# Down gathers that lead the up gathers by a growing distance, with the mixing layer and the last gates placed beside the up gathers that remain

**Profiler page.** One profiled execution on the slowest core, in us unless ns is written; L12 is line 12 of the kernel. 1 busy time (PEld: TensorE's weight loads), 2 busy tenths in 40 slices (PEclk: granted clock), 3 DMA queues, 4 the chain that ended last, 5 costly groups with the idle time before them and its releaser, 6 DMA issues.

```text
span 3508.9 us, 30318 instructions
## 1 busy us (share of the span) xinstructions
PE 1967.2 (56%) x9949; PEld 935.6 (27%) x9949; DVE 2017.0 (57%) x4967; ACT 686.0 (20%) x1897; POOL 2069.1 (59%) x2098
## 2 busy tenths in 40 slices
PE   8998996444444444443446984444444444444457
PEld 3554653111221111111212452121211211111212
DVE  1244427666666666665762247666666666666642
ACT  3021223121112111122221022111111112121212
POOL 1313215777677767776773027777677677766660
PEclk9999798676666666666668996666665777667678
DMA  6213147999999999999998259999999999999992
GB/s 230 80 64 108 48 156 271 409 409 409 386 409 409 409 385 409 409 409 401 409 409 306 73 193 391 409 409 409 387 409 409 390 405 409 409 408 409 408 368 83
DMA packets 334191, 1168.08 MB, mean 333 GB/s; under 512 B 36026, under 2 KB 39380, under 8 KB 331732
## 3 DMA queue, kind: packets, MB, share of 16 engines
q0 software_dynamic: 294912, 1073.87, 77.4%
q1 hardware_dynamic: 39124, 92.27, 7.1%
HBM read 1163.92 MB, written 2.10 MB: 332 GB/s over the span
## 4 chain that ended last, share of the span: by engine, by line
DMA 29%; POOL 26%; PE 22%; issue 11%; DVE 5%; ACT 1%; POOLq 0%; DVEq 0%; ACTq 0%
PE banks L689 16%; POOL ring L653 16%; POOL scr L644 10%; DMA ring<-in_expert_v,idx_v 8%; DMA scr<-in_peer_down,idx 7%; DMA ring<-in_peer_up,idx_v 7%; DMA scr<-in_expert_u,idx 6%; PE banks L1044 5%; DVE scr L1894 2%; ACT hT L1211 0%; POOL ring L620 0%; DMA ring<-in_w_mod 0%; DVE const L1748 0%; DVE X L1911 0%; ACT hT L1225 0%
## 5 line engine op out<-in xcount | busy, mean ns | idle before, releaser
L1894 DVE CUSTOM_DVE_ANT_0 scr<-scr,banks 128x1024 f32<-128x1024 f32 x1024 | 1228.8, 1219 | 831.4 <-DMA scr<-in_expert_u,idx 411.4
L1044 PE MATMUL banks<-ring 128*32 128x512 f32 x4096 | 833.6, 956 | 1310.0 <-DMA ring<-in_expert_v,idx_v 654.7
L644 POOL DMA_INDIRECT scr<-in_expert_u,idx x512 | 486.9, 951 | 336.3 <-DVE idx L1870 155.5
L1044 PEld LDWEIGHTS banks<-ring 128*32 128x32 f32 x4096 | 163.8, 147 | 1723.1 <-issue 1704.5
L653 POOL DMA_INDIRECT ring<-in_expert_v,idx_v x512 | 480.4, 938 | 230.4 <-issue 137.2
L644 POOL DMA_INDIRECT scr<-in_peer_down,idx x512 | 487.0, 951 | 216.3 <-issue 136.7
L653 POOL DMA_INDIRECT ring<-in_peer_up,idx_v x512 | 481.2, 940 | 220.4 <-issue 138.9
L689 PE MATMUL banks<-ring,scr 128*128 128x128 f32 (+1 forms) x2112 | 311.9, 313 | 73.9 <-DVE X L1911 65.9
L689 PEld LDWEIGHTS banks<-ring,scr 128*128 128x128 f32 x2112 | 284.9, 217 | 92.4 <-DVE X L1911 66.5
L617 POOL TENSOR_TENSOR ring<-ring,silu 128x4096 f32<-128x4096 f32 x8 | 56.2, 7022 | 312.3 <-DMA ring<-in_w_mod 312.3
L689 PE MATMUL banks<-ring,hT 128*128 128x512 f32 x512 | 224.8, 597 | 1.8 <-DVE hT L1792 1.0
(11 more groups left out here) (211 smaller groups left out, 1959.1 us busy)
## 6 DMA issues: line engine op xcount, KB each, us to landing
ring<-in_w_mod SPq DMA_DIRECT2D x12, 2048.0 KB, 8.6
ring<-in_w_in SPq DMA_DIRECT2D x7, 2048.0 KB, 12.8
scr<-in_peer_w_q SPq DMA_DIRECT2D x1, 8192.0 KB, 28.0
scr<-in_peer_down,idx POOLq DMA_INDIRECT x512, 11.7
ring<-in_peer_up,idx_v POOLq DMA_INDIRECT x512, 12.0
scr<-in_w_q SPq DMA_DIRECT2D x1, 8192.0 KB, 23.5
scr<-in_expert_u,idx POOLq DMA_INDIRECT x512, 12.3
ring<-in_expert_v,idx_v POOLq DMA_INDIRECT x512, 12.2
```

Of the source, the lines that this page charges most:

```text
L644: nc.gpsimd.indirect_dma_start(u_rows[:, k % SLOTS, :], None, table_u, bass.IndirectOffsetOnAxis(idx[:, n % IDX_SLOTS, k:k + 1], 0)).then_ ...
L1044: last = nc.tensor.matmul(psum[2 + c][32 * g:32 * g + 32, :], spread[:, n % 2, k, :], v_rows[k % SLOTS][:, c * CW:(c + 1) * CW], start=(h ...
L1894: V.tensor_tensor_reduce(u_rows[:, k % SLOTS, :], u_rows[:, k % SLOTS, :], xn, 1.0, 0.0, ALU.mult, ALU.add, dots[:, n % 2, k:k + 1]).then_ ...
```

**Old kernel.**

| what | value |
|---|---|
| time, median of 3 runs | 3512.94 us (3509.25 to 3514.47) |
| profiled execution, its own time | 3510.88 us |
| span of the profile | 3508.9 us |
| PE busy | 1967.2 us (56%) |
| VectorE (DVE) busy | 2017.0 us (57%) |
| ScalarE (ACT) busy | 686.0 us (20%) |
| GpSimd (POOL) busy | 2069.1 us (59%) |
| gathers (queue q0) | 1073.87 MB, 77.4% of 16 DMA engines' span |
| HBM rate over the span | 332 GB/s |

**Reference program.**

```python
def peer_block(xb, w_q, sub_keys, expert_u, expert_v):      # xb: 128 tokens
    q = (xb @ w_q).reshape(T, PEER_HEADS, 2, PEER_HALF)
    s = jnp.einsum('thpd,hpkd->thpk', q, sub_keys)
    sv, si = lax.top_k(s, PEER_TOPK)
    ...
    top_s, pos = lax.top_k(cand, PEER_TOPK)
    eidx = jnp.take_along_axis(cidx, pos, axis=-1)
    gate = jax.nn.softmax(top_s.astype(jnp.float32), axis=-1).astype(xb.dtype)
    u = jnp.take(expert_u, eidx, axis=0)                    # "down" gather
    act = jax.nn.gelu(jnp.einsum('thkd,td->thk', u, xb))
    v = jnp.take(expert_v, eidx, axis=0)                    # "up" gather
    return jnp.einsum('thk,thkd->td', gate * act, v)
```

**Change tried.**

- The u gathers are issued at 16 for every 12 v gathers, and not at one for one. The distance between them grows from 24 to 152 gathers, and u ends 36 batches (144 v gathers) before v. The packed indices and weights are kept for 16 heads. The 8 buffers for u and the 8 for v stay as they are.
- Beside the last v batches of the first expert layer (batches 94 to 120 of 128) stands the mixing of tokens 0 to 375, from projections of the first three token tiles. Tokens 376 to 511 are mixed in a late part, which stands at the start of the second expert layer.
- Beside the last v batches of the second expert layer stand the gates, the products and the last norm of tiles 0 to 2. Tile 3 follows the last batch.
- The query weights of the second expert layer are loaded in two halves, and the first waits for the late part's second projection. No gather of the second expert layer is issued before the late part's last bank is written.

```diff
+V_HEADS = 16
+N_ROWS = N_HEADS * TOPK
+N_BATCH = N_ROWS // 4
...
+EARLY = L - P - PAD
+LATE = L - EARLY
...
+def clock(batch):
+
+    return U_LEAD + 16 * batch // 3
+
+
+def u_issued(batch):
+
+    return min(N_ROWS, clock(batch))
+
+
+def heads_at(batch, offset):
+
+    before = clock(batch - 1) if batch > 0 else U_LEAD - 1
+    return [n for n in range(N_HEADS) if before < TOPK * n + offset <= clock(batch)]
...
+            sp.wait_ge(q_done, N_HEADS - PH // 2)
             w_in_2_rows = a["w_in_2"][0].rearrange("(k p) n -> p k n", p=P)
-            sp.dma_start(w_in_2[:, :, 0:2 * CW], w_in_2_rows[:, :, CW:3 * CW]).then_inc(w_q_in, 16)
-
-            sp.wait_ge(x_added, 1 + TT)
-
+            sp.dma_start(w_in_2[:, :, 0:2 * CW], w_in_2_rows[:, :, CW:3 * CW]).then_inc(w_taps_in, 16)
+            sp.wait_ge(q_done, N_HEADS)
...
+            sp.wait_ge(v_used, N_ROWS + V_CREDIT)
+            for col in (0, CW):
+                load_chunk(chunk_number("w_o_2", col))
+            load_chunk(chunk_number("keys_2"))
+            sp.wait_ge(x_added, 1 + TT)
             sp.dma_start(row_b[:, :], a["g_final_2"].partition_broadcast(P)).then_inc(row_b_in, 16)
-            full(sp, "cb", 3)
-            sp.dma_start(w_q, a["w_q_2"][0].rearrange("(k p) n -> p k n", p=P)).then_inc(w_q_in, 16)
-
+            w_q_2_rows = a["w_q_2"][0].rearrange("(k p) n -> p k n", p=P)
+            full(sp, "cvL")
+            sp.dma_start(w_q[:, :, 0:2 * CW], w_q_2_rows[:, :, 0:2 * CW]).then_inc(w_q_2_in[0], 16)
+            full(sp, "cbL", 1)
+            sp.dma_start(w_q[:, :, 2 * CW:4 * CW], w_q_2_rows[:, :, 2 * CW:4 * CW]).then_inc(w_q_2_in[1], 16)
...
-                for first in range(0, N_HEADS * TOPK, QUADS):
-                    for i in range(first, first + QUADS):
+                for b in range(N_BATCH):
+                    for i in range(QUADS * b, QUADS * b + QUADS):
                         v_gather(i // TOPK, i % TOPK)
-                    for i in range(first + U_LEAD, min(first + U_LEAD + QUADS, N_HEADS * TOPK)):
+                    for i in range(u_issued(b), u_issued(b + 1)):
                         u_gather(i // TOPK, i % TOPK)
-
-            gathers(0, a["peer_down"][0], a["peer_up"][0], ("wo", TT - 1, 1))
-
-            pool.wait_ge(u_used, TT * PH * TOPK + SLOTS)
-            for i in range(2):
-                nc.gpsimd.memset(z_pad[i], 0.0).then_inc(pads_zeroed, 1)
-                nc.gpsimd.memset(u_pad[i], 0.0).then_inc(pads_zeroed, 1)
+                    if b in beside:
+                        beside[b]()
...
+            gathers(0, a["peer_down"][0], a["peer_up"][0], ("wo", TT - 1, 1), {96: zero_pads})
+
+            empty(pool, "cbL", 1)
+            full(pool, "pyL", 1)
             gathers(1, a["expert_u_2"][0], a["expert_v_2"][0], ("wo2", TT - 1, 1))
...
+                start(scores, block_rows, move_idx)
+                scores(2)
+                move_idx(1)
+                move_weights(0)
+                for batch in range(N_BATCH):
+                    for m in heads_at(batch, 0):
+                        if m % PH == 0 and m > 0:
+
+                            pe.wait_ge(u_used, (n0 + m) * TOPK + SLOTS)
+                            block_rows()
+                    for m in heads_at(batch, TOPK + 4):
+                        move_weights(m)
+                    for m in heads_at(batch, SLOTS - TOPK):
+                        move_idx(m)
+                    for m in heads_at(batch, SLOTS - 2 * TOPK):
+                        scores_q(m)
+                    for m in heads_at(batch, SLOTS - 2 * TOPK + 4):
+                        scores_s(m)
+                    add_up(batch)
+                    if batch in beside:
+                        beside[batch]()
...
+            def early_cols(name, j, c0):
+
                 o = begin(name, j)
-                mix_products(o, c0 + j * P, slice(0, L)).then_inc(bank_ready, 1)
-
-
-            early, late = slice(0, L - P), slice(L - P, L)
-            begun = [("cc", 0, 0), ("cv", 0, CW), ("cc", 1, P), ("cv", 1, CW + P)]
-
-            def early_products(which):
-                pe.wait_ge(w_q_in, 32)
-
-                pe.wait_ge(s_copied, TT * PH)
-                pe.wait_ge(idx_packed, TT * PH)
-                pe.wait_ge(w_packed, TT * PH)
-                empty(pe, "nt", "gm", TT - 2, 0)
-                empty(pe, "nt", "gm", TT - 2, 1)
-                for name, j, c0 in which:
-                    mix_products(psum[jobs.bank[jobs.number(name, j)]], c0, early)
-
-            beside = {2 + t: (lambda t=t: tile_rows("gm", t)) for t in range(TT - 1)}
-            beside[PH - 2] = lambda: early_products(begun[:2])
-            beside[PH - 1] = lambda: early_products(begun[2:])
-            peer(0, raw_keys.rearrange("p h s d -> p (h s) d"), "wo", w, "n1", beside)
-            tile_rows("gm", TT - 1)
-            all_empty(pe, "nt", "gm", TT - 1, 1)
-            for name, j, c0 in begun:
-                mix_products(begin(name, j), c0, late).then_inc(bank_ready, 1)
-
-            pe.wait_ge(x_added, 1 + TT)
-            for j in range(2, 4):
-                mix_cols("cc", j, 0)
-                mix_cols("cv", j, CW)
-            pe.wait_ge(w_mix_in, 32)
-            for g in range(4):
-                mix_cols("pu", g, 2 * CW)
+                mix_products(o[:, 0:L - P], c0 + j * P, slice(0, L - P)).then_inc(bank_ready, 1)
...
+            def first_cols():
+                pe.wait_ge(w_taps_in, 16)
+                for t in range(TT - 1):
+                    for half in range(2):
+                        empty(pe, "nt", "gm", t, half)
+
+                pe.wait_ge(w_packed, N_HEADS)
+                pe.wait_ge(idx_packed, N_HEADS)
+                early_cols("cc", 0, 0)
...
+            beside = {94: lambda: tile_rows("gm", 0), 95: lambda: tile_rows("gm", 1), 100: lambda: tile_rows("gm", 2),
+                      101: first_cols, 109: first_pool_cols}
             for j in range(4):
-                mix_cols("cb", j, 3 * CW)
-            pe.wait_ge(pool_w_in, 16)
-            for g in range(4):
-                o = begin("py", g)
-                pe.wait_ge(pooled, g + 1)
-                mm(o[:, :], pool_w[:, g, :], mix[:, 4 + g, :], 0, 1).then_inc(bank_ready, 1)
-            empty(pe, "cb", 3)
-            empty(pe, "py", 3)
-            w = [use_chunk("w_o_2", CW * n) for n in range(2)]
-
-            def p_cols():
+                if j > 0:
+                    beside[101 + 2 * j] = lambda j=j: early_cols("cc", j, 0)
+                    beside[109 + j] = lambda j=j: early_cols("pu", j, 2 * CW)
+                beside[102 + 2 * j] = lambda j=j: early_cols("cv", j, CW)
+                beside[113 + j] = lambda j=j: early_cols("cb", j, 3 * CW)
+                beside[117 + j] = lambda j=j: early_pool(j)
+            peer(0, start_first, beside)
...
+            def late_cols(name, c0):
+
+                o = begin(name)
+                for j in range(4):
+                    last = mix_products(o[:, j * P:(j + 1) * P], c0 + j * P, slice(L - P, L))
+                last.then_inc(bank_ready, 1)
...
+            def start_second(scores, block_rows, move_idx):
+
+                tile_rows("gm", TT - 1)
+                w = [use_chunk("w_o_2", CW * n) for n in range(2)]
+                for j in range(4):
+                    empty(pe, "cb", j)
+                    empty(pe, "py", j)
+                project("wo2", 0, w)
+                all_empty(pe, "nt", "gm", TT - 1, 1)
+                late_cols("ccL", 0)
+                late_cols("cvL", CW)
+                use_chunk("keys_2", 0)
+                raw = at(ring, (chunk_number("keys_2") % RING) * KT * CW, 2 * PH, P)
+                keys(1, raw, range(3))
+                tile_rows("gf", 0)
+                late_cols("puL", 2 * CW)
+                pe.wait_ge(x_cur_set, TT + 1)
+                empty(pe, "ccL")
+                scores(0)
+                for n in range(2):
+                    o = begin("cbL", n)
+                    for j in range(2):
+                        last = mix_products(o[:, j * LATE:(j + 1) * LATE], 3 * CW + (2 * n + j) * P, slice(EARLY, L))
+                    last.then_inc(bank_ready, 1)
+                empty(pe, "nt", "gf", 0, 0)
+                empty(pe, "nt", "gf", 0, 1)
+                block_rows()
+                pe.wait_ge(late_pooled, 1)
+                for n in range(2):
+                    o = begin("pyL", n)
+                    for g in (2 * n, 2 * n + 1):
+                        last = mm(o[:, (g % 2) * LATE:(g % 2 + 1) * LATE], pool_w[:, g, :], mix[:, 4 + g, EARLY:L], 0, 1)
+                    last.then_inc(bank_ready, 1)
+                keys(1, raw, (3,))
+                empty(pe, "cvL")
+                scores(1)
+                move_idx(0)
+                project("wo2", 1, w)
+                for n in range(2):
+                    empty(pe, "cbL", n)
+                    empty(pe, "pyL", n)
+                for t in (2, 3):
```

(264 more changed lines are left out.)

498 lines of the change are left out of this document (245 added, 253 removed).

**Predicted.** The prediction took the memory rate (402 GB/s) to bound both expert layers, with DMA engines starved between them. Gains of 141 us against 90 for tails and 13 for stalls: 3513 - 141 + 90 + 13 = 3475 us, range 3425 to 3525.

**Effect.** The edit cost 0.99% of the run time.

The changed kernel takes 3546.12 us (median of 6 runs, 3541.72 to 3549.54), and the kernel before 3512.48 us (6 runs). The ratio is 1.0099, with a 95% interval from 1.0086 to 1.0112: it is slower by 1%, or 34 us. The profiled execution has a span of 3544.2 us, 35.3 us over that of before.

The account below looks back on a forecast made before the run.

Parts of the forecast that it names:

- Gap between the layers: From the first layer's last v matmuls to the second's first v gather: 219 us falls to 115, about 104 gained.
- lead of 24 u gathers: Between the layers, u gathers that stay there after the change, priced at 31 us within the 115 us.
- Tails: In both layers, 144 v gathers run alone, not 24: a cost of 45 us a layer, 90 in all.
- The turn: In the tails, 8 v buffers reissued after their matmuls: 12.3 to 13.8 us for two batches, against 10.4 at memory rate.
- End: Behind the second layer's last v matmuls: only tile 3 stays, about 29 us of 66, so 37 us go.
- Faster pace of VectorE: VectorE must take a head in about 37 us rather than 41; 13 us allowed for stalls.
- The way to a slower time: Tail work blocks TensorE at low clock, VectorE lags: 9 us a batch, 140 us a layer, about 3555 us; chance 0.13.

**Why the prediction of 3475 us was wrong.**

The main cause of the slower time: in each layer the change ends the u gathers (of down rows) 144 v gathers (of up rows) early, and those 144, the tail, run with 8 buffers, two batches of four. One turn (matmuls, four further issues, 5.3 to 6.6 us to landing) takes about 14 us for 8 gathers, where the memory needs 10.4. With 8 more v buffers in the second layer's tail alone, and all else kept, the kernel fell from 3546.1 to 3492.9 us, below the 3512.5 of the kernel before, and the tail from 268 to 217 us. With the work beside both tails cut to an eighth it stayed at 3545.1 us. So the cost of the second layer's tail is that of too few buffers. In the first layer's tail the buffers' turn still held the rate (270 us) when the work beside it was cut to an eighth, but no run gave that tail more buffers.

The forecast was a gain of 141 us against a cost of 103, net 38 us faster. The traces have 85 against 120, net 35 slower, 73 us apart. Term by term:

- **Gap between the layers, forecast 104 us gained, measured 57.8. This is the step that failed**, with 46 of the 73 us of error. The forecast had 219 us from the last v matmuls of the first layer to the first v gather of the second, and estimated that 115 stay. It had two faults. The forecast took the time up to a v gather on the chain at 2126.18 for the time up to the first one; the first was issued at 2110.37, so 16 us that it counted as idle were already the ramp. And it priced the lead of 24 u gathers, issued ahead of the first v gather (the ramp), at the memory rate, 31 us. The ramp is 62.5 us in the changed kernel, and it had been 51.4 in the kernel before, since u gathers wait for VectorE to free their buffers: twice, for 33 us together, and 22 before. With the late projections and the output projections cut to an eighth it still took 48.4 us. The part ahead of the ramp was sized well: 79.3 us from the end of the last v matmuls, 83 from their start, against the 84 that the 115 us leave for it.
- **Tails, forecast 90 us, measured 105.6** (58.4 and 47.2). The mechanism was right. Against 144 gathers at the memory rate (188 us) the forecast had a loss of 65 us in each tail, 20 of which the kernel before had too. Measured are 80 us in each, and 22 and 33 in the kernel before. The turn was put at 12.3 to 13.8 us for two batches; it is 14.0 to 14.4. With the work beside it cut to an eighth, TensorE idles 6 us in each turn and takes the first batch in 3.64 us, as at the low clock (14.0 us). Beside a mixing projection of 5.4 us and v matmuls of 1.9 it is busy without a gap, at the full clock, and needs 7.2 us a batch by itself (14.4 us for two).
- **End, forecast 37 us gained, measured 27.3.** The forecast left 29 us for the last tile of tokens, tile 3. It takes 36.7 us from the start of the last v matmuls; its gates and products alone are a run of 17.4 us.
- **Faster pace of VectorE, forecast 13 us, measured 14.9** (10.1 and 4.8, ahead of the tails). The size came out; that VectorE's pace is all of it is not shown. VectorE is busy for 227.7 us of 300 and still keeps the gathers at 404 GB/s. From 2200 to 3100 us GpSimd waits 74.7 us for buffers that VectorE frees (12.5 in the kernel before), and 3.1 us for those of TensorE (39.8).
- **The way to a slower time.** The forecast named tails of 9 us a batch, by TensorE and VectorE being late, and 3555 us. That value doesn't follow from its own terms: 140 us over the memory rate in each of two layers, less the 20 that were lost before, are 240, and 3513 - 141 + 240 + 13 is 3625. So it is luck that the time came out near 3555 us. It did so by another way: about 7.1 us a batch, with a smaller gain between the layers.

One float32 matmul of 512 columns stands in these traces as two records of 0.437 us at the full clock (32 records, 13.97 us, for the 16 matmuls of one tile's output projection). The Trainium skill, "FP8 and Floating Point Precision", section "TensorE Precision Notes", says that true FP32 takes four passes through the array. An estimate from that is 4 x 512 columns at 2.4 GHz, 0.853 us a matmul; the trace, with 0.873, agrees. At that price the late projections and output projections weigh on the gap: with the late ones at one of eight k steps the gap fell from 141.8 to 122.8 us, and with the output projections too to 98.6.

The landing of a gather in the tail has a median of 6.0 us from its issue, by the changed kernel's trace between 1800 and 1900 us. The Trainium skill, "DMA: Bandwidth & Descriptors", section "Anatomy of one DMA — SWDGE (gpsimd) path", gives 2.0 us plus the bytes at 436 GB/s, by which 512 KB would be an estimate of 3.2 us. The measured time of these gathers by index is nearly twice that, and it decides. An estimate of the turn with the page's figure, 3.7 us of issues, 3.2 us of landing and 1.9 us of matmuls, would be 8.8 us, under the memory's 10.4 us, and by it the tail would have cost nothing.

What stays open: whether 16 buffers would help the first layer's tail. TensorE is busy without a gap at 7.2 us a batch in 16 of its 36 batches, so at most the others could gain. Nor did a run take VectorE's other work out of the ramp. The scratch memory that would hold the first tail's buffers is in use by the mixing, and it was not tried.

**What to carry to other kernels.**

When two streams of gathers with 8 buffers each reach the memory rate together (402 to 404 GB/s here), one of them alone may not (294 to 300 GB/s here). Before one is let finish early, count what is left: buffers of the remaining stream against its turn (last issue to landing, plus the use, plus the issues), here 14 us for 8 gathers where the memory needs 10.4; the finished stream's buffers are free to be given to it. And price the refilling of a pipeline from the same ramp in the trace before (51 us here), not from its bytes (31 us).

**What the runs showed of the hardware.**

- How long an indirect gather of 512 KB takes from issue to landing goes with what is in flight, and not with the number of streams. One stream with 8 buffers: a median of 6.0 us (changed kernel, 1800 to 1900 us) at 296 GB/s. Two streams of 8: 11 us at 402 GB/s (kernel before, 2700 to 3000 us). One stream with 16 buffers: 12.0 us at 409 GB/s (3400 to 3430 us of the run with more buffers in the second tail), a batch of four every 5.12 us.
- GpSimd is busy 0.94 us with such a gather and issues the next one 1.24 us after it, when nothing holds it up (both kernels' ramps).
- Less work for TensorE beside the tails gave no time back (3545.1 us after 3546.1): TensorE stood idle for part of each turn, the granted clock over 1800 to 1900 us fell from 1.00 to 0.74, and a batch of v matmuls behind an idle time took 3.64 us and not 1.92.
